# Pooling columns projected first from unshifted rows, with shift chunks loaded later, in a transformer layer on eight cores

## The edit

The pooling columns (`win` chunks 0 and 1) are projected first, from rows that are normalised and turned but neither scaled nor shifted; the scale is multiplied into the rows of those two weight chunks on VectorE. The start loads `win` 0 and the four scale chunks, and the first group of four tiles is accumulated in four parts, one behind each scale chunk. The four shift chunks are loaded and multiplied later, among the pooling projections, into buffers of their own; `modulate` then scales and shifts `hxT` in place on VectorE, ahead of keys and queries. There are four buffers for rows of `x` in place of two. One eviction moves a whole bank of turned rows in place of two halves. Keys and values, then the two query halves follow, and the items of the second pooling half leave the pipeline. In attention three pooling pieces come first, and three `wada` chunks last.

```diff
 
         wring = [buf(O_CP + i * 16384, [128, 16, 512], BF16) for i in range(2)]
-        xt = [buf(O_QT + i * 8192, [128, D], F32) for i in range(2)]
+        xt = [buf(O_QT + i * 8192, [128, D], F32) for i in range(2)] + [buf(O_GB + 8192 + i * 8192, [128, D], F32) for i in range(2)]
+        ashift = [buf(kT.off, [128, 16, 512], BF16), buf(O_QT + 16384, [128, 16, 512], BF16)]
         xn = [buf(O_QT + 16384 + i * 4096, [128, D], BF16) for i in range(4)] + [buf(U[1].off + i * 4096, [128, D], BF16) for i in range(4)]
-        hxc = buf(U[1].off + 8192, [128, 16, 256], BF16)
+        hxc = buf(O_QT, [128, 16, 256], BF16)
         o = O_GB
...
+        def win_load(n, sl):
+            s.dma("pool", wring[sl].ap, win_d[n], "g_w%d" % sl, writes=[wring[sl].k()])
+
+        def wada_load(ch, dst, group):
+            s.dma("pool", dst.ap, wada_d[ch], group, writes=[dst.k()])
 
 
+        def xt_of(k):
+            return xt[k % 4] if k < 16 else xt[k - 14]
+
+        def xn_of(k):
+            return xn[k % 8] if k < 16 else xn[k - 10]
+
         def x_load(k, after=()):
-            s.dma("sp", xt[k % 2].ap, row_src(k), "g_x%d" % (k % 2), reads=after, writes=[xt[k % 2].k()])
+            t_ = xt_of(k)
+            s.dma("sp", t_.ap, row_src(k), "g_x%d" % xt.index(t_), reads=after, writes=[t_.k()])
...
+        tcnt = {"i": 0}
 
         def x_turn(g, jp):
 
             nt = 4 if g < 4 else 2
-            b = jp % 4
+            b = 4 + tcnt["i"] % 3
             W = nt * 128
...
-            for half in range(2):
-                j = 2 * jp + half
-                src = bank(b).bitcast(BF16)[:, half * 512:half * 512 + W]
-                if g < 4:
-                    dst, dk = hxT.ap[:, j, g * 512:(g + 1) * 512], hxT.k(j, (g * 512, (g + 1) * 512))
-                else:
-                    dst, dk = hxc.ap[:, j, :], hxc.k(j)
-                if jp % 2 == 0:
-                    s.op("dve", lambda e, j=j, src=src, dst=dst: e.tensor_scalar(out=dst, in0=src, scalar1=ABv[:, ai, j:j + 1], scalar2=modsb[:, j, bc:bc + 1], op0=ALU.mult, op1=ALU.add),
-                         reads=[ps(b), "AB%d" % ai, "mod0"], writes=[dk])
-                else:
-                    s.op("act", lambda e, j=j, src=src, dst=dst: e.activation(out=dst, in_=src, func=AF.Identity, scale=ABv[:, ai, j:j + 1], bias=modsb[:, j, bc:bc + 1]),
-                         reads=[ps(b), "AB%d" % ai, "mod0"], writes=[dk])
...
-        x_load(0)
-        x_load(1)
+                     reads=[xn_of(4 * g + q_).k((j * 128, (j + 1) * 128)) for q_ in range(nt)] + ["ident"], writes=[ps(b)])
+            src = bank(b).bitcast(BF16).rearrange("p (a t) -> p a t", a=2)[:, :, 0:W]
+            j2 = (2 * jp, 2 * jp + 2)
+            if g < 4:
+                dst, dk = hxT.ap[:, j2[0]:j2[1], g * 512:(g + 1) * 512], hxT.k(j2, (g * 512, (g + 1) * 512))
+            else:
+                dst, dk = hxc.ap[:, j2[0]:j2[1], :], hxc.k(j2)
+            if tcnt["i"] % 2 == 0:
+                s.op("dve", lambda e: e.tensor_copy(out=dst, in_=src), reads=[ps(b)], writes=[dk])
+            else:
+                s.op("act", lambda e: e.activation(out=dst, in_=src, func=AF.Copy), reads=[ps(b)], writes=[dk])
+            tcnt["i"] += 1
+
+        def scale_win(slot, kcs):
+            for kc in kcs:
+                s.op("dve", lambda e, kc=kc: e.tensor_scalar(out=slot.ap[:, kc, :], in0=slot.ap[:, kc, :], scalar1=ABv[:, 0, kc:kc + 1], scalar2=None, op0=ALU.mult),
+                     reads=[slot.k(kc), ("AB0", kc // 4)], writes=[slot.k(kc)])
+
+        def modulate(g):
+
+            a = 0 if g < 4 else 1
+            for j in range(16):
+                v, vk = (hxT.ap[:, j, g * 512:(g + 1) * 512], hxT.k(j, (g * 512, (g + 1) * 512))) if g < 4 else (hxc.ap[:, j, :], hxc.k(j))
+                s.op("dve", lambda e, j=j, v=v: e.tensor_scalar(out=v, in0=v, scalar1=ABv[:, a, j:j + 1], scalar2=modsb[:, j, a:a + 1], op0=ALU.mult, op1=ALU.add),
+                     reads=[vk, ("AB%d" % a, j // 4), ("mod", j // 4)], writes=[vk])
+
+        def inproj(slot, src, t, b, kcs=range(16)):
+            s.op("pe", [lambda e, kc=kc: e.matmul(bank(b), lhsT=src.ap[:, kc, t * 128:(t + 1) * 128], rhs=slot.ap[:, kc, :], start=(kc == 0), stop=(kc == 15)) for kc in kcs],
+                 reads=[slot.k((kcs[0], kcs[-1] + 1)), src.k((kcs[0], kcs[-1] + 1), (t * 128, (t + 1) * 128))], writes=[ps(b)])
+
+        def u_out(n, t, b):
+            u_ = U[n]
+            if t % 2:
+                s.op("dve", lambda e: e.tensor_copy(out=u_.ap[:, t, :], in_=bank(b)), reads=[ps(b)], writes=[u_.k(t)])
+            else:
+                s.op("act", lambda e: e.activation(out=u_.ap[:, t, :], in_=bank(b), func=AF.Copy), reads=[ps(b)], writes=[u_.k(t)])
+
+
+
+        ascale = [wring[1], ashift[0]]
+        win_load(0, 0)
+        for c in range(2):
+            wada_load(4 + c, ascale[c], "g_a%d" % c)
         for k in range(4):
-            x_rows(k)
-            if k < 2:
-                x_load(k + 2)
+            x_load(k)
...
-        for ch in range(8):
-            for piece in wada_pieces(ch, wring[ch % 2], 7):
+        for k in range(4):
+            x_rows(k)
+        for jp in range(8):
+            x_turn(0, jp)
+        for c in range(4):
+            for piece in wada_pieces(4 + c, ascale[c % 2], 7):
                 piece()
-            ring1_load()
-        x_load(4, after=[("mod", 6)])
-        x_load(5, after=[("mod", 6)])
-        for a in range(2):
-            s.op("dve", lambda e, a=a: e.scalar_tensor_tensor(out=ABv[:, a, :], in0=modsb[:, 16:32, a], scalar=1.0, in1=vecs[:, 0:16], op0=ALU.add, op1=ALU.mult),
-                 reads=["mod1", "vecs"], writes=["AB%d" % a])
+            if c < 2:
+                wada_load(6 + c, ascale[c], "g_a%d" % c)
+            if c == 2:
+                for k in range(4, 8):
+                    x_load(k, after=[("mod", 6)])
+            for a in range(2):
+                s.op("dve", lambda e, a=a, c=c: e.scalar_tensor_tensor(out=ABv[:, a, 4 * c:4 * c + 4], in0=modsb[:, 16 + 4 * c:20 + 4 * c, a], scalar=1.0, in1=vecs[:, 4 * c:4 * c + 4],
+                                                                       op0=ALU.add, op1=ALU.mult),
+                     reads=[("mod", 4 + c), "vecs"], writes=[("AB%d" % a, c)])
+            scale_win(wring[0], range(4 * c, 4 * c + 4))
+            for t in range(4):
+                inproj(wring[0], hxT, t, t, range(4 * c, 4 * c + 4))
...
-        for jp in range(8):
-            x_turn(0, jp)
         for k in range(4, 8):
             x_rows(k)
-            x_load(k + 2)
-        slot = wring[0]
-        for g in range(4):
+            x_load(k + 4)
+
+        def shift_chunk(c):
+            for piece in wada_pieces(c, ashift[c % 2], 7):
+                piece()
+
+        win_load(1, 1)
+        wada_load(0, ashift[0], "g_a1")
+        for t in range(4):
+            u_out(0, t, t)
+            x_turn(1, 2 * t)
+            x_turn(1, 2 * t + 1)
+        for g in range(1, 4):
+            for k in range(4 * g + 4, min(4 * g + 8, 16)):
+                x_rows(k)
+                if k + 4 < 16:
+                    x_load(k + 4)
+            if g == 2:
+                wada_load(1, ashift[1], "g_a2")
             for tt in range(4):
                 t = 4 * g + tt
-                b = 4 + t % 3
-                inproj(slot, hxT, t, b)
-                s.op("dve" if tt % 2 else "act",
-                     (lambda e, b=b, t=t: e.tensor_copy(out=U[0].ap[:, t, :], in_=bank(b))) if tt % 2 else
-                     (lambda e, b=b, t=t: e.activation(out=U[0].ap[:, t, :], in_=bank(b), func=AF.Copy)),
-                     reads=[ps(b)], writes=[U[0].k(t)])
-                k = 4 * g + 8 + tt
-                if k < 18:
+                inproj(wring[0], hxT, t, t % 4)
+                u_out(0, t, t % 4)
+                if g < 3:
+                    x_turn(g + 1, 2 * tt)
+                    x_turn(g + 1, 2 * tt + 1)
+                if t == 12:
+                    shift_chunk(0)
+                    wada_load(2, ashift[0], "g_a1")
+            if g == 2:
+                x_load(16)
+                x_load(17)
+            if g == 3:
+                for k in (16, 17):
                     x_rows(k)
-                if k + 2 < 18:
-                    x_load(k + 2)
-                x_turn(g + 1, 2 * tt)
-                x_turn(g + 1, 2 * tt + 1)
-        ring1_load()
+        win_load(4, 0)
+        scale_win(wring[1], range(16))
+        for t in range(16):
+            inproj(wring[1], hxT, t, t % 4)
+            u_out(1, t, t % 4)
+            if t == 0:
+                shift_chunk(1)
+                wada_load(3, ashift[1], "g_a2")
+            if t == 3:
+                shift_chunk(2)
+            if t == 7:
+                shift_chunk(3)
+                modulate(0)
+                modulate(1)
+                s.op("dve", lambda e: e.memset(V.ap[:, :, :, 128:130], 1.0), writes=[V.k()])
+            if t < 8:
```

(61 more changed lines are left out.)

## The program it belongs to

```python
mod_lat = jax.nn.silu(c) @ w_ada[layer] + b_ada[layer]        # (B, 6D)
sh_m, sc_m, g_m, sh_f, sc_f, g_f = jnp.split(mod_lat, N_MOD, axis=-1)
...
hc = _rmsnorm(ctx, norm_mix[layer]) * (1.0 + csc_m) + csh_m
kv_c = hc @ w_in[layer][:, POOL_W + ATTN_W:]
...
hx = _rmsnorm(x, norm_mix[layer]) * (1.0 + sc_m[:, None]) + sh_m[:, None]
p_x, q_x, k_x, v_x = _split_proj(hx @ w_in[layer])
...
win_mean = (cs[:, hi, gi] - cs[:, lo, gi]) / (hi - lo).astype(jnp.float32)[None, :, :, None]
pooled = (win_mean - uf).astype(u.dtype)  # (B, T, G, C)
mixed = jnp.einsum('btgc,gcd->btgd', pooled, w_grp).reshape(B, T, POOL_W)
```

## The kernel as it stood

| | |
|---|---|
| time, median of three runs | 3034.76 us (3032.61 to 3037.6) |
| profiled execution, time | 3032.37 us |
| span of its slowest core (3) | 3030.7 us |
| spans of the eight cores | 3010.5 to 3030.7 us |
| mean granted TensorE clock of the cores | 0.978 to 0.980 of full speed |
| TensorE busy in the span | 2765.2 us (91%) |
| VectorE, ScalarE busy | 894.3 us (30%), 737.4 us (24%) |
| DMA moved, HBM read | 276.70 MB, 474.52 MB |

### One profiled run, no edit

One profiled execution on the slowest core, in us unless ns is written; L12 is line 12 of the kernel. 1 busy time (PEld: TensorE's weight loads), 2 busy tenths in 40 slices (PEclk: granted clock), 3 DMA queues, 4 the chain that ended last, 5 costly groups with the idle time before them and its releaser, 6 DMA issues.

```text
span 3030.7 us, 40764 instructions; the slowest of 8 cores (3010.5 to 3030.7 us)
## 1 busy us (share of the span) xinstructions
PE 2765.2 (91%) x16084; PEld 1365.0 (45%) x16084; DVE 894.3 (30%) x1468; ACT 737.4 (24%) x1260; POOL 143.0 (5%) x268
## 2 busy tenths in 40 slices
PE   0269998999999999999999999788999999999995
PEld 0134444677654444444444444334444444444442
DVE  0034660222224114214214214532033133133136
ACT  1144663788734200000000002124000000000012
POOL 0001220000000000000000000000000000000000
PEclk9979999999999999999999999999999999999998
DMA  8961124555564244344344344753343443443443
GB/s 177 177 191 29 29 70 72 96 102 102 101 166 79 47 79 78 72 81 77 71 82 77 71 82 77 195 139 56 70 85 69 76 85 68 77 86 67 78 85 130
DMA packets 33019, 276.70 MB, mean 91 GB/s; under 512 B 4288, under 2 KB 4544, under 8 KB 4800
## 3 DMA queue, kind: packets, MB, share of 16 engines
q0 software_dynamic: 24192, 217.23, 40.0%
q1 hardware_dynamic: 8640, 56.86, 5.3%
HBM read 474.52 MB, written 16.78 MB: 162 GB/s over the span
## 4 chain that ended last, share of the span: by engine, by line
PE 86%; DMA 9%; DVE 2%; ACT 1%; issue 1%; SPq 0%; DVEq 0%; POOL 0%; ACTq 0%; POOLq 0%
PE ps L809 40%; PE ps L862 20%; PE ps L406 9%; PE ps L765 6%; PE ps L669 4%; DMA arena<-x 4%; PE ps L655 4%; DMA arena<-wada 2%; DMA out<-arena 2%; PE ps L337 1%; DVE arena L869 1%; PE ps L630 1%; DMA arena<-wgu 1%; ACT arena L374 1%; DMA arena<-wo 1%
## 5 line engine op out<-in xcount | busy, mean ns | idle before, releaser
L809 PE MATMUL ps<-arena 128*128 128x512 bf16 x5632 | 1227.1, 381 | 14.0 <-DMA arena<-wgu 5.7
L809 PEld LDWEIGHTS ps<-arena 128*128 128x128 bf16 x5632 | 552.9, 98 | 686.1 <-issue 28.5
L862 PE MATMUL ps<-arena 128*128 128x512 bf16 x2816 | 609.1, 379 | 0.0
L813 ACT ACTIVATE arena<-ps 128x512 f32<-128x512 f32 x176 | 105.2, 598 | 1550.5 <-PE ps L809 1550.5
L814 DVE TENSOR_TENSOR arena<-ps,arena 128x512 bf16<-128x512 f32 x176 | 121.7, 691 | 1097.9 <-PE ps L809 1089.5
L862 PEld LDWEIGHTS ps<-arena 128*128 128x128 bf16 x2816 | 275.5, 98 | 332.2
L406 PE MATMUL ps<-arena 128*128 128x512 bf16 x1312 | 300.4, 386 | 21.5 <-DVE arena L399 11.0
L745 DVE TENSOR_TENSOR arena<-ps,arena 128x512 f32<-128x512 f32 x320 | 221.1, 691 | 321.1 <-PE ps L862 233.3
L658 ACT ACTIVATE arena<-ps 128x1024 bf16<-128x1024 f32 x288 | 281.9, 1023 | 82.1 <-PE ps L655 79.5
L765 PE MATMUL ps<-arena 128*128 128x512 bf16 x1024 | 231.2, 389 | 32.0 <-DVE arena L745 25.4
L746 DVE TENSOR_TENSOR arena<-arena 128x512 f32<-128x512 f32 x320 | 221.6, 692 | 72.1 <-DMA arena<-x 39.3
(11 more groups left out here) (76 smaller groups left out, 943.6 us busy)
## 6 DMA issues: line engine op xcount, KB each, us to landing
arena<-wgu POOLq DMA_DIRECT2D x88, 1024.0 KB, 8.7
arena<-wada POOLq DMA_DIRECT2D x24, 2048.0 KB, 15.7
arena<-wd POOLq DMA_DIRECT2D x32, 1408.0 KB, 9.9
arena<-x SPq DMA_DIRECT2D x32, 1024.0 KB, 8.2
arena<-wo POOLq DMA_DIRECT2D x16, 1024.0 KB, 9.6
out<-arena SPq DMA_DIRECT2D x16, 1024.0 KB, 6.6
arena<-win POOLq DMA_DIRECT2D x5, 2048.0 KB, 16.1
arena<-ctx SPq DMA_DIRECT2D x2, 1024.0 KB, 5.1
```

The source lines that it names most:

```text
L809: s.op("pe", [lambda e, kc=kc, g_=g_, b=b: e.matmul(bank(b), lhsT=w4[:, g_, kc, :], rhs=cat_ap(kc, *cr), start=(kc == 0), stop=(kc == 15)) ...
L813: s.op("act", lambda e: e.activation(out=sgb.ap, in_=bank(gb_), func=AF.Silu), reads=[ps(gb_)], writes=[sgb.k()])
L862: s.op("pe", [lambda e, fl=fl, t=t, w3=w3: e.matmul(bank(t), lhsT=actT.ap[:, fl, t * 128:(t + 1) * 128], rhs=w3[:, fl, :], start=(fl == 0) ...
```

## Measured

The kernel needs nearly the same time, 0.47% less.

The kernel changed takes 3022.5 us (median) against 3034.76 us before. The ratio is 0.9953, with a 95% interval from 0.9937 to 0.9969: faster by 0.5%, or some 14 us by the ratio, where 33 us had been forecast. Comparisons leave out executions in which the cores of a die ran at a lower clock.

What follows compares the result with a forecast made beforehand. It took loads to bound the kernel up to 258 us, TensorE behind that. Projections ending at 457 us against 495 win 38 us, some 5 are lost: 3002 us, between 2991 and 3017.

Steps and rivals of the forecast that it cites:

- the start is bound by loads: Kernel up to 258 us: bound by loads, with TensorE idle for 161 us in all before the change.
- Dense work: Projections after the new start: TensorE works densely from about 142 us, once rows 4 to 7 are landed and turned.
- these rows 40 us: New start: rows 4 to 7 land beside two chunks in 40 us, from about 93 to about 133.
- The time per chunk, 12 to 14 us: Start: some ten chunks' worth of HBM reads in 122.5 us, about 12 to 14 us each, by estimate.
- 307 us of TensorE's own work: Projections: tile groups of 3.45 us, four chunks of 1.9 and turns, some 307 us, ending at 449.
- 8 for low clock and late rows: Projections: 8 us added to the 449 us end, giving 457 against 495 before.
- The tail of the last query tile: Before attention: squares, sums, scaling and three rotations of the last query tile end about 7 us behind its matmuls.
- the first pooling window's wait for its bands: Start of attention: this 8.5 us wait would mostly overlap with the last query tile's chain.
- The strongest case against: Start: rows 4 to 7 crawl in behind chunks until 195 us, tail exposed on top of the bands' wait: near 3041 us.

## Review

### Why the prediction was right in direction and wrong in size

The change was forecast to save 33 us and made the kernel faster by 0.5%, some 14 us. The main cause of the measured outcome: taking four of eight modulation chunks out of the start brought the request for rows 4 to 7, and with it the turning of row group 1 (tiles 4 to 7), forward by 29 us, from 173.8 to 144.7, and 19 us were given back by waits that the new order puts behind that point. With the squares of rows 8 to 15 moved a group ahead and the scaling of the second weight chunk spread over four tiles, 13.7 us of these come back, and the kernel takes 0.9905 of the time before, in place of 0.9953.

- That the start is bound by loads, and that fewer chunks ahead of the first eviction shorten it, was right. TensorE's idle time up to attention fell from 161 to 139 us.
- Dense work, TensorE without pauses, was forecast from 142 us. The first tile group of group 1 ran at 152.4. The last of rows 4 to 7 landed at 140.4 us and not at 133, and squares, normalising and a slow turning (6.3 us) followed. The forecast gave these rows 40 us, from a load of 35.6 us in the trace before; that was row 5 alone, and all four took 47 us from the request, before (122.8 to 169.5) as after (93.3 to 140.4). The time per chunk, 12 to 14 us, was about right: the ten chunks' worth of reads in 122.5 us are by the bytes nearer nine (15.5 MB written by chunks, twice that read, and 5.5 MB of rows and small loads), so 14 us each. What the forecast took as given is that these rows are asked for only when scale chunk 6 is multiplied (the seventh of eight chunks before, the third of four after, at 91.7 us); the DMA moved next to nothing from 62 to 71 us (0.00 and 0.01 of its time). Without that condition group 1 is turned at 113.4 us, and the kernel takes 0.9893 of the time before, in place of 0.9953.
- The end of the projections was summed from that start, 307 us of TensorE's own work and "8 for low clock and late rows": 457 us, measured 477.5. **The step that failed** is the term of 8 us. It measured some 31 us: 26 of waits from the turning of group 1 on, and 5 to 6 at the low clock behind them. The waits are twice 6.9 us for normalised rows, 8.2 for the scaled chunk, the rest for evictions. None of these is a late load: the rows and the chunk were on chip, and other work stood ahead of theirs. Before, one tile of rows was squared behind each tile group, a whole group ahead of its turning. In the changed program four squares stand together, 8.9 us on ScalarE (152.04 to 160.94), with the eviction of a finished tile group queued behind them, and TensorE can neither turn nor go on. The sixteen scalings (4.3 us) stand behind two tiles of context rows in the same way. The diff showed this order; the sum counted the work of each engine and not what each group of work waits for.
- TensorE's own work was put too high: 307 us from dense work on, by the measured durations nearer 294 (the turnings, put at some 30 us, take about 18). It hid part of the miss, which is luck: 152 + 294 + 31 = 477 us, against the 477.5 measured.
- The tail of the last query tile, 7 us, was right (6.1 of waits, 6.7 from the last tile group to attention), and so was its overlap with the first pooling window's wait for its bands, which fell from 8.5 to 2.8 us.
- Attention became 5 us shorter in the mean, about what that wait lost. The feed-forward differs by 3.5 us in the mean, less than single cores differ; nothing was run on it.

The strongest case against, rows 4 to 7 crawling in behind two chunks, came true in the loads and not in the time: they took 47 us beside the chunks, as they had before. It did not make the kernel slower, since the request itself came 30 us earlier, at 93.3 in place of 122.8 us.

What of the whole change earns the gain is not the projection order alone. In the old order, with all eight chunks in front, four row buffers alone give 3 us, and buffers with the early request 14.5 us, as much as the change. With the same buffers and the same request, the new order still takes less than the old: 0.9953 against 0.9989 of the time before with the late request, 0.9893 against 0.9952 with the early one, some 11 and 18 us. Early request and rows a group ahead together bring it to 2986.5 us, 0.9849. Some 5 us of the order's gain is the shorter attention; how much of the rest is the four chunks and how much the evictions of a whole bank was not taken apart.

### To carry to other kernels

When a stage is reordered, look at each engine's queue at the point where TensorE takes over: a lump of four row tiles right ahead of the matmuls that need them cost TensorE most of its length (8.9 us of squares, a wait of 6.9). One tile at a time a group earlier, the same work cost 2.0 us where tile groups ran in between, and as much as the lump where none did. Ask for each load when its buffer is free, and look in the trace for a load that waits for something it doesn't need while the DMA stands still. When summing a new start, sum engine work only after the waits of each group are drawn, since the total of the work says nothing of what a group waits for.

### What the runs showed of the hardware

A row tile of 1024 KB landed a median 6.8 us after its issue in the first 260 us before, where at most two were asked for at a time. After, from 91 to 141 us, with four asked for beside two weight chunks (2048 KB written, twice that read), the median was 31.3 us. There the DMA was busy all the time (0.99), the rows' queue had 30.8% of the engines' time and the chunks' queue 68.5%.

```profile
q0 software_dynamic: 393, 5.65, 68.5%
q1 hardware_dynamic: 668, 4.95, 30.8%
...
arena<-x SPq DMA_DIRECT2D x6, 1024.0 KB, 31.3
```

The Trainium skill, page "DMA: Bandwidth & Descriptors", section "Queues, rings and completion order", says that each engine takes the queues that have work in turn, a whole packet at a time. The trace agrees in so far as both queues advance together, and not in equal shares of time.

After each of the longer waits the next sixteen matmuls of 512 columns took 4.5 to 6.4 us in place of 3.6. The granted clock was 0.55 of full speed from 195.3 to 201.7 us before and 0.67 from 232.0 to 237.3 us after, where such a group ran: for a part of it the lower of its two levels (1.2 and 2.4 GHz). After a wait of 6.9 us the turning took 1.86 in place of 1.06 us and the tile group 4.9 in place of 3.6, so such a wait cost some two microseconds more than its length.
